# Hybrid decoder trunk: the value sum of the experts with value rows as weights and 384 tokens as the moving side

### What is the reference?

```python
def peer_ffn(h, w_q, sub_keys, u, v):
    ...
        gates = jax.nn.softmax(best_s, axis=-1)
        u_sel = u[experts]
        v_sel = v[experts]
        act = jax.nn.gelu(jnp.einsum("nd,nhkd->nhk", xb, u_sel).astype(F32))
        coeff = (gates * act).astype(xb.dtype)
        return jnp.einsum("nhk,nhkd->nd", coeff, v_sel)
...
for l in range(DEPTH):
    ...
    h = rmsnorm(x, norm_ffn[l])
    x = x + peer_ffn(h, peer_w_q[l], peer_sub_keys[l], peer_u[l], peer_v[l]).astype(x.dtype)
return rmsnorm(x, norm_final)
```

### What does the change do?

In the value phase the two operands of each matmul change places: a 128x128 piece of the value rows is the weight and the coefficients of 384 tokens are the moving side, for each of the eight feature chunks, which takes all eight PSUM banks (columns 128 to 511 of each) instead of six whole ones. The sums then lie transposed already. The three ScalarE copies out of PSUM, the 24 TensorE transposes of the dense tokens and their semaphore `y_evac` go; eight transposes of the gathered tokens stay and write columns 0 to 127. TensorE waits for the last `key_out` before the phase, as banks 0 and 1 are now used. The norm ahead of each layer and the last one use bank 0 instead of 7.

```diff
@@ -76,7 +76,7 @@
 V_RAW = (64, 68, 60, 16, 20, 36, 40, 44)
 V_SLOTS = 8
 V_GOT = (8, 10, 12, 14, 72, 87, 89, 91)
-G_IN, K_IN, V_CHI, V_CLO, Y_GOT, Y_TOK = (54, 24), (48, 30), 75, 81, 97, 48
+G_IN, K_IN, V_CHI, V_CLO, Y_GOT = (54, 24), (48, 30), 75, 81, 97
 NQB = 16
 NB = NQB + NK
 TILE_KEYS = (12, 20, 20, 20)
@@ -470,7 +470,7 @@
             fresh = [0]
             held = [None]
 
-            def norm(bk=7):
+            def norm(bk=0):
                 for k in range(KC):
                     t.take(sq_ready)
                     ins = pe.matmul(ps[:, bk, :], ones[:, :], pg(YT + k), start=k == 0, stop=k == KC - 1)
@@ -830,27 +830,19 @@
 
                 pe.wait_ge(gate_staged, (l + 1) * N_UNIT)
                 pe.wait_ge(dot_done, (l + 1) * P)
+                pe.wait_ge(key_out, (l + 1) * NB)
                 for b in range(NK):
                     pe.wait_ge(v_lo, l * NK + b + 1)
                     pe.wait_ge(c_lo, l * NK + b + 1)
-                    for q in range(NTILE - 1):
-                        col = slice(q * P, (q + 1) * P)
-                        chi, clo = hpart(V_CHI, b % VG)[:, col], hpart(V_CLO, b % VG)[:, col]
-                        for i, (w, page) in enumerate(((chi, v_high(b)), (chi, v_raw(b)), (clo, v_high(b)))):
-                            for h in range(2):
-                                ins = pe.matmul(ps[:, 2 + 2 * q + h, :], w, hf(page + h), start=b == 0 and i == 0, stop=b == NK - 1 and i == 2)
+                    for k in range(KC):
+                        q = slice(k * P, (k + 1) * P)
+                        vhi, vlo = hf(v_high(b), 2)[:, q], hf(v_raw(b), 2)[:, q]
+                        for i, (w, c) in enumerate(((vhi, V_CHI), (vlo, V_CHI), (vhi, V_CLO))):
+                            ins = pe.matmul(ps[:, k, P:T], w, hpart(c, b % VG), start=b == 0 and i == 0, stop=b == NK - 1 and i == 2)
                     ins.then_inc(mix_done, 1)
-                t.take(y_evac, NTILE - 1)
                 t.take(add_done, P)
-                y_tok = pg3(Y_TOK, NTILE - 1, D)
                 for k in range(KC):
-                    if k >= 6:
-                        pe.wait_ge(acc_done, l * KC + k - 5)
-                    q = slice(k * P, (k + 1) * P)
-                    pe.transpose(ps[:, k % 6, 0:P], pg(Y_GOT, 2)[:, q], ident)
-                    for tile in range(NTILE - 1):
-                        ins = pe.transpose(ps[:, k % 6, (tile + 1) * P:(tile + 2) * P], y_tok[:, tile, q], ident)
-                    t.tell(ins, yt_done)
+                    t.tell(pe.transpose(ps[:, k, 0:P], pg(Y_GOT, 2)[:, k * P:(k + 1) * P], ident), yt_done)
 
             pe.wait_ge(c_loaded, 32)
             t.take(ones_ready)
@@ -938,7 +930,7 @@
                 if first and l < L:
                     ahead(l, 0)
                 t.take(norm_sum)
-                f(pg(ROOT), ps[:, 7 if first else OUT_BANKS[0], :], ACT.Sqrt, norm_root, scale=scale, bias=eps_c)
+                f(pg(ROOT), ps[:, 0 if first else OUT_BANKS[0], :], ACT.Sqrt, norm_root, scale=scale, bias=eps_c)
 
             jobs = [0]
 
@@ -1248,9 +1240,6 @@
                     split_values(b)
                 if l + 1 < L:
                     ahead(l + 1, 1)
-                act.wait_ge(mix_done, (l + 1) * NK)
-                for q in range(NTILE - 1):
-                    f(pg(Y_TOK + 2 * q, 2), ps[:, 2 + 2 * q:4 + 2 * q, :], ACT.Copy, y_evac)
             norm(L, True)
 
 
@@ -1536,7 +1525,7 @@
                     dve.scalar_tensor_tensor(out=pg(Y_GOT, 2), in0=pg(V_GOT[s], 2), scalar=coef[:, b:b + 1], in1=pg(Y_GOT, 2), op0=mul, op1=add).then_inc(add_done, 1)
                 for k in range(KC):
                     t.take(yt_done)
-                    tt(pg(XT + k), pg(XT + k), ps[:, k % 6, :], add, acc_done)
+                    tt(pg(XT + k), pg(XT + k), ps[:, k, :], add, acc_done)
 
             v(dve.memset(cols[:, :], 0.0))
             v(dve.memset(eps_c, EPS))
```

More of the change, by code:

```diff
@@ L258, in build_program @@
         v_hi, v_lo, c_ready, c_hi, c_lo, mix_done = map(sem, ("v_hi", "v_lo", "c_ready", "c_hi", "c_lo", "mix_done"))
-        y_evac, yt_done, acc_done = sem("y_evac"), sem("yt_done"), sem("acc_done")
+        yt_done, acc_done = sem("yt_done"), sem("acc_done")
         gates_dram = nc.dram_tensor("gates_dram", (L * N_GRAN, P, NK * NG), F32, kind="Internal").ap()
```

### Where does the old version spend its time?

How to read it: one execution, slowest core, us unless ns; L and a number is a source line. 1 busy time by engine, 2 the same in 40 slices (tenths; PEclk the granted TensorE clock), 3 DMA queues, 4 the chain that set the end, 5 groups by cost and what they waited for, 6 DMA issues and landing times.

```text
span 4249.6 us, 52679 instructions
## 1 busy us (share of the span) xinstructions
PE 3915.9 (92%) x20314; PEld 3412.4 (80%) x20314; DVE 2691.9 (63%) x4398; ACT 1810.1 (43%) x2741; POOL 2022.0 (48%) x1038
## 2 busy tenths in 40 slices
PE   7899868899999999999989988788999999999998
PEld 5578656689989997888866886666999899978886
DVE  4624684238886648878656346822588766488876
ACT  4542443233347653333344434432333576433333
POOL 3333233348875555544323323243588655555551
PEclk9999889999999999999999998899999999999999
DMA  2110101238878899999622101022488788999994
GB/s 102 65 60 11 40 11 65 94 121 261 273 247 317 314 339 372 354 363 348 221 93 70 50 21 35 16 75 94 132 288 275 241 321 308 366 367 349 355 358 160
DMA packets 270936, 844.70 MB, mean 199 GB/s; under 512 B 24896, under 2 KB 90592, under 8 KB 268128
## 3 DMA queue, kind: packets, MB, share of 16 engines
q1 hardware_dynamic: 196960, 572.87, 38.2%
q0 software_dynamic: 73728, 268.47, 17.6%
HBM read 736.39 MB, written 104.86 MB: 198 GB/s over the span
## 4 chain that ended last, share of the span: by engine, by line
PE 73%; DVE 15%; DMA 5%; ACT 4%; POOL 3%; issue 1%; SPq 0%; DVEq 0%; ACTq 0%; POOLq 0%
PE ps L841 24%; PE ps L781 21%; PE ps L509 8%; DVE mid L1267 5%; PE ps L754 4%; PE ps L821 3%; DMA ring<-in_wstream 2%; DVE mid L1358 2%; DVE mid L1273 2%; POOL ring_r L1730 1%; PE ps L650 1%; PE ps L639 1%; DVE back L1267 1%; ACT mid L906 1%; PE ps L647 1%
## 5 line engine op out<-in xcount | busy, mean ns | idle before, releaser
L781 PE MATMUL ps<-ring_r 128*128 128x384 f32 (+1 forms) x3712 | 1001.8, 345 | 18.3 <-POOL ring_r L1730 17.5
L1730 POOL TENSOR_TENSOR ring_r<-ring,ring_r 128x1024 fp32r<-128x1024 f32 x232 | 581.8, 2509 | 427.3 <-ACT ring_r L1172 426.6
L781 PEld LDWEIGHTS ps<-ring_r 128*128 128x128 f32 x3712 | 681.9, 190 | 39.5 <-issue 16.6
L841 PE MATMUL ps<-mid_r,back_r 128*128 128x512 f32 x2880 | 663.2, 391 | 10.3 <-DVE back_r L1531 10.3
L841 PEld LDWEIGHTS ps<-mid_r,back_r 128*128 128x128 f32 x2880 | 543.5, 189 | 124.2 <-DVE mid_r L1529 11.1
L781 PE MATMUL ps<-mid_r,ring_r 128*128 128x384 f32 (+1 forms) x1856 | 635.8, 343 | 0.0
L1702 POOL TENSOR_TENSOR ring_r<-ring,ring_r 128x1024 fp32r<-128x1024 f32 x94 | 249.9, 2661 | 506.0 <-ACT ring_r L916 488.1
L1744 POOL DMA_INDIRECT resid<-in_vexp,back x128 | 238.6, 1864 | 385.4 <-DVE back L1536 382.6
L841 PE MATMUL ps<-ring_r,back_r 128*128 128x512 f32 x1728 | 397.0, 389 | 0.3 <-DVE back_r L1531 0.3
L841 PEld LDWEIGHTS ps<-ring_r,back_r 128*128 128x128 f32 x1728 | 324.3, 188 | 67.9 <-DVE ring_r L1529 0.7
L1183 ACT ACTIVATE back<-ps 128x384 f32<-128x384 f32 x256 | 125.8, 492 | 561.7 <-PE ps L781 553.7
(11 more groups left out here) (245 smaller groups left out, 7109.3 us busy)
## 6 DMA issues: line engine op xcount, KB each, us to landing
ring<-in_wstream SPq DMA_DIRECT2D x326, 512.0 KB, 3.8
mid<-in_vexp SPq DMA_DIRECT2D x160, 512.0 KB, 13.5
back<-in_wstream SPq DMA_DIRECT2D x98, 512.0 KB, 3.7
keys_dram<-back SPq DMA_DIRECT2D x256, 192.0 KB, 5.5
ring<-in_vexp SPq DMA_DIRECT2D x96, 512.0 KB, 9.0
gates_dram<-mid SPq DMA_DIRECT2D x6, 4096.0 KB, 19.8
gates_dram<-back SPq DMA_DIRECT2D x6, 4096.0 KB, 16.0
mid<-keys_dram SPq DMA_DIRECT2D x16, 1536.0 KB, 20.3
```

The lines of the kernel that those rows point to most:

```text
L781: ins = pe.matmul(ps[:, n % 2, 0:T - lo_col], w, x_, start=k == 0 and i == 0, stop=k == KC - 1 and i == 2)
L841: ins = pe.matmul(ps[:, 2 + 2 * q + h, :], w, hf(page + h), start=b == 0 and i == 0, stop=b == NK - 1 and i == 2)
L1730: pool.tensor_tensor(hf(u_raw(n), 2), pg(u_raw(n), 2), hf(u_high(n), 2).bitcast(F32), ALU.subtract).then_inc(u_lo, 1)
```

### What were the times without the change?

| | before |
|---|---|
| time, median of 3 runs | 4255.82 us (4249.51 to 4261.01) |
| time of the profiled execution | 4251.52 us |
| its span | 4249.6 us |
| TensorE matmuls busy | 3915.9 us, 92% |
| VectorE busy | 2691.9 us, 63% |
| ScalarE busy | 1810.1 us, 43% |
| GpSimd busy | 2022.0 us, 48% |
| share of the last chain: value matmuls (L841) | 24% |
| share of the last chain: key matmuls (L781) | 21% |
| value phases, first to last matmul | 1584.3 to 2114, and 3687.9 to 4218.5 us |

### What happened to the run time?

About level: a run takes 0.22% more time than it did.

The changed kernel takes 4260.97 us (median of 20 runs, 4250.85 to 4270.53) against 4253.1 us for the kernel before on the same chip (20 runs). The ratio is 1.0022, 95% interval [1.0014, 1.0031]: slower by 9 us, between 6 and 13 us. The profiled execution has a span of 4259.5 us. The experiments further down were taken with 18 more runs of the kernel before; one of them, at 10176.56 us, was in a slow state and is left out, and the other 17 have a median of 4253.99 us.

A forecast was written before the change was run, and what follows sets the result against it. The prediction took TensorE to bound the kernel where the change acts. It summed 4255.8 + 19.7 - 1 - 9.6 = 4265 us, 0.2% slower, 8 times in 10 between 4254 and 4275.

The forecast's parts named there:

- The value phases are bound by TensorE: Value phases: matmul runs behind matmul with one long wait of 5.69 us, so a block costs its matmuls in a row.
- The key phase shows the price of the new shape: Value phases: 24 matmuls a block cost 4.16 us, as in the key phase, against 4.08; +19.7 us on 256 blocks.
- The wait near the phase's start hides a little: Start of value phase: blocks ahead of the data wait hide about 1 us, together with the new wait for banks 0 and 1.
- The end of the layer gives back 4.8 us each: End of each layer: three copies and 24 of 32 transposes go, all on the path; -9.6 us in all.
- its three pieces: New end of the layer, before the norm's matmuls: one short transpose (0.3 us), one addition (0.7) and one square (0.7).
- The way to a clear loss, 4276 us: Value phases lose 0.1 us a block, early wait hides nothing, tail returns 3.2 us a layer; slower by over 0.3%: 0.30.

### Why was the prediction right, and where its terms were off?

**The main cause.** The change is slower because it spreads the same columns over more matmuls, and each matmul costs a fixed 13.3 ns on top of its columns: 20.5 us in all, of which the shorter end of the two layers gives back only 12.0 us. Three widths show the fixed cost, each read from start to start at a granted clock of 1.00 (2.4 GHz). From one width to the next 128 columns add 53.3 ns, so a column takes 1/2.4 ns:

| columns | start to start | columns alone | rest | seen in |
|---|---|---|---|---|
| 512 | 226.7 ns | 213.3 ns | 13.3 ns | value phase before |
| 384 | 173.3 ns | 160.0 ns | 13.3 ns | value phase after, and the key phase of both |
| 256 | 120.0 ns | 106.7 ns | 13.3 ns | old matmuls cut in two |

The widths 512 and 256 were run with the old choice of operands and 384 with the new one, and one line fits all three, so the swap of the operands has no price of its own in the pace. Six more matmuls a block (24 for 18) on 256 blocks are 1536 x 13.3 ns = 20.5 us. With the old matmuls cut to 256 columns, 36 a block and nothing else changed, the kernel took 4310.96 us in one run, against a median of 4253.99: the number of matmuls moves the time by itself. With the old matmuls in an order that uses no weights twice in a row the pace stayed at 226.7 ns, so lost reuse of weights is not the cause. The runs don't tell whether the 13.3 ns belong to the matmul or to the weight load that goes with each.

The Trainium skill, TensorE: Matmul & The Clock Gate, section "Back-to-back issue gap", gives columns / 2.4 + 2.5 ns for an isolated gap at full clock. The traces agree with the slope; the constant is 13.3 ns here, where float32r matmuls run in a stream, each with its own weight load, and so not isolated. By the page's constant six more a block would be an estimated 3.8 us in all; the measurement decides.

**Point by point.**

- *The value phases are bound by TensorE, so a block costs its matmuls.* Right. In both kernels the phase has one long gap near its start (and in layer 2 before one more of 0.29 us), and then TensorE runs without idle time.
- *The key phase shows the price of the new shape, 4.16 us a block for 4.08, +19.7 us.* Right: 4.16 us measured, against 4.08, which is +20.5 us with paces that are not rounded to a block. With the new matmuls and the end of the layer as it was, the kernel took 4272.31 us, ratio 1.0052 [1.0036, 1.0068], +22 us; that holds the new wait and the shorter early wait too, and the pieces of its trace add up to 19.9 us.
- *The wait near the phase's start hides a little, about 1 us net of the new wait for banks 0 and 1.* Right in kind and nearly in size. This wait ends when the next keys, gates and value rows have arrived and are split. In layer 1 of the kernel before the value page was asked for at 1608.78 us, 20 us after the matmuls that free its buffer had ended (near 1588.4 us), and was there 11.10 us later. The end of the wait came 37.6 to 39.0 us after the last key matmul in both layers of all six kernels traced, whether a block took 4.08, 4.16 or 4.32 us. So what TensorE does longer ahead of it is hidden: eight blocks at 0.08 us more and the new wait of 0.89 us, 1.5 us a layer, 3.1 us in all. The new wait itself costs 1.8 us, which leaves -1.3 us. The pair of traces shows -2.3 us: the wait went from 5.69 to 3.00 us in layer 1, and from 4.58 and 0.29 to 3.52 us in layer 2, 4.0 us in all. The further 1 us is luck of this pair, as layer 1's data came 1.1 us sooner behind the key phase; with the same matmuls and the old end of the layer the waits were 3.70 and 4.39 us.
- *The end of the layer gives back 4.8 us each, -9.6 us, as copies, transposes and then the norm's matmuls stood in a row.* The step was right and the term under-sized: -6.8 us in layer 1 and -5.2 us in layer 2, -12.0 us, counted from the end of the last value matmul to the norm's first matmul. Two things were missed. The prediction put 2.0 us for the new end of the layer (4218.5 to 4220.5), though its three pieces add up to 1.7 us, and 1.78 us was measured; with the old end at 6.93 us that is 5.2. And in layer 1 the transposes ran at the lower clock behind the 3.23 us in which TensorE waited for the copies, which the new end of the layer does not have. With the copies and the transposes of the dense tokens left out of the kernel before, and nothing else (its result is then another), it took 4239.45 us, ratio 0.9962 [0.9943, 0.9981].
- *4265 us, +9 us on the time before.* Measured +9 us by the ratio (1.0022, between 6 and 13 us). The absolute median is 4260.97 us, in part since the kernel before also measured 2.7 us less in the longer set of runs. The trace's own sum is 20.5 - 2.3 - 12.0 = +6.2 us, at the lower edge of the interval; whether the rest of the 9 us is more than noise stays open. That the predicted +9 is the ratio's 9.4 to a fraction is partly luck: the terms measured in the trace differ from the predicted ones by +0.8, -1.3 and -2.4 us.
- *The way to a clear loss, 4276 us: gaps between matmuls that grow with their number, no hiding, copies alone saved.* It didn't happen: the pace is 0.1733 us in both layers, 0.08 us more a block and not 0.1, the wait hid its part, and the end of the layer gave more than the copies. (The three terms as written add up to 4275.0 us, not 4276.)

The lower clock is seen in windows of the kernel before (PE, PEld, DVE, ACT, POOL busy, then the granted clock): layer 1's transposes, then layer 2's, then the matmuls right behind the early wait.

```profile
2117.30:2120.80 3.50, 3.46 (x17) 3.46 (x18) 1.90 (x3) 2.72 (x4) 0.00 (x0) 0.51 0.00 0
4221.70:4225.20 3.50, 3.47 (x32) 3.47 (x33) 2.67 (x4) 3.30 (x5) 0.00 (x0) 1.00 0.00 0
...
3725.80:3730.00 4.20, 4.16 (x10) 3.32 (x11) 4.20 (x5) 1.47 (x2) 1.01 (x1) 0.50 1.03 409
```

Both gaps were 3.23 us; the clock behind the first was 0.51 (the 1.2 GHz level), behind the second 1.00. So this part comes and goes. Of the eight such ends of a layer on record (two in the kernel before, and two each with the old end put back, with the matmuls cut to 256 columns and with the matmuls reordered) five took 8.58 to 8.61 us and three 6.93 to 6.95. The new end of the layer takes 1.8 us, so it gives back 5.2 or 6.8 us a layer; the 12.0 us measured are one of each. What decides between the two after the same 3.23 us of waiting isn't shown.

### What carries over to other kernels?

When operands change places in a matmul, count the instructions as well as the columns: a phase bound by TensorE paid a fixed price for each here (13.3 ns), and a phase of the same kernel that already runs the new shape gives it before anything is built. The copy and transpose pass at the end of a layer was on the path here and paid in full; look for where the next dependent matmul starts, not only for the length of the pass. Here both are real, 20.5 us against 12.0. By these terms the swap would pay where it adds no matmuls, that is with 512 columns in each; this is an estimate, as no run has it.

### What did the runs show of the hardware that was not expected?

- The fixed cost of 13.3 ns is the same at 256, 384 and 512 columns, while a weight load's record lasts 0.188 us beside 512 and 384 columns and 0.192 us beside 256. Weight loads can start every 0.120 us, so the record's length was no bound on the pace here.
- Even the shorter wait, 3.00 us, is followed by matmuls at the lower clock. A window of the changed kernel right behind it (same columns) shows 0.53:

```profile
1617.50:1621.00 3.50, 3.50 (x12) 3.50 (x13) 3.50 (x5) 1.47 (x2) 1.01 (x1) 0.53 1.03 407
```

The first 72 matmuls there took 14.30 us in place of 12.72, a loss of 1.6 us, as the first 54 did before the change (13.93 in place of 12.44, 1.5 us). In layer 2 it was 2.8 us after a wait of 3.52 us (15.54 in place of 12.72), and 2.9 us before the change (15.31 in place of 12.44).
